# Two experts fixed as the first of two lanes of a mixture-of-experts layer, with the routing chain and the final sums in another order

## The diff under test

Experts 0 and 1 leave the sort: they are the first of lane 0 and of lane 1 whatever their counts (each takes at least one block), and the thresholds that cut the sorted rest into lanes are shifted by their blocks. Their weights are loaded at fixed addresses, expert 0's after the modulation matmuls and expert 1's behind the stores of `h2`. The first loads of the other lanes come in the order 2, 3, 4, lane 2's after `hot_used` and before the wait for `sgu_done`. `shared_gu(2)` is split into three pieces between the small matmuls of the routing chain, `shared_down(0)` goes behind `shared_gu(3)`, and GpSimd's `place_rows(2)` ahead of `shared_mid(2)`. In the final sums the shared expert's columns 0 to 511 are added by one matmul with the identity in place of an addition on VectorE; ScalarE evacuates shared tiles ahead of the diagonal matrices; VectorE's last step of a tile (`finish`) moves into the middle of the next tile's sum.

```diff
@@ -43,6 +43,7 @@
...
 GW = TURNS + 1
+FIXED = 2
 SKIP = 100000.0
@@ -106,6 +107,9 @@
...
         vcode = sb("vcode", [P, NT * TOPK])
+        sortc = sb("sortc", [NE, 2 * NE + 2 + 1 + U])
+        fixed, later = sortc[:, 0:NE + 1], sortc[:, NE + 1:2 * NE + 2]
+        free, fixed_below = sortc[:, 2 * NE + 2:2 * NE + 3], sortc[:, 2 * NE + 3:2 * NE + 2 + U]
         wkf = sb("wkf", [P, NT * TOPK])
@@ -147,6 +151,8 @@
...
         below, above, cuts, laneof = (cols[:, 16 + 8 * i:16 + 8 * i + U - (i < 3)] for i in range(4))
+        pair_units, lead, sofar = (cols[:, 9 + i:10 + i] for i in range(3))
+        shift, thresh = (cols[:, 96 + 8 * i:96 + 8 * i + U - 1] for i in range(2))
         below_sum, step2 = cols[:, 48:48 + U - 1], cols[:, 56:56 + U - 1]
@@ -448,6 +454,13 @@
...
                     sp.dma_start(dst, src).then_inc(item_in[i % NFRONT], 16)
+            def load_fixed(e):
+                for k, name in enumerate(("w_gate", "w_up")):
+                    sp.dma_start(gate_up(e)[:, k], A[name][0, e].rearrange("(p c) n -> p c n", c=KC)).then_inc(w_in[e], 16)
+                sp.dma_start(down(e), A["w_down"][0, e].rearrange("(c p) n -> p c n", c=2)).then_inc(d_in[e], 16)
+
+            sp.wait_ge(mod_done, 6)
+            load_fixed(0)
             for t in range(NT):
@@ -487,19 +500,17 @@
...
             sp.dma_start(shd, A["ws_down"][0].rearrange("(p c) n -> p (c n)", c=2)).then_inc(shd_in, 16)
+            load_fixed(1)
             for s in h2_stored:
...
             sp.wait_ge(steer_ready, 1)
-            for u in (0, 1):
-                fetch_gate_up(0, u)
-                fetch_down(0, u)
+            sp.wait_ge(hot_used, NT)
+            fetch_gate_up(0, 2)
+            fetch_down(0, 2)
             sp.wait_ge(sgu_done, NT)
...
             fetch_down(0, 3)
-            sp.wait_ge(hot_used, NT)
-            fetch_gate_up(0, 2)
-            fetch_down(0, 2)
             fetch_gate_up(0, 4)
@@ -681,9 +692,9 @@
...
                 shared_gate(t)
+            shared_gate(NT - 1)
             shared_out(0)
             shared_y(0)
-            shared_gate(NT - 1)
             shared_out(1)
@@ -729,19 +740,20 @@
...
             act.wait_ge(moe_done, 1)
+            shared_out(2)
             weight_diag(0)
-            shared_out(2)
             shared_y(2)
+            shared_out(3)
             weight_diag(1)
-            shared_out(3)
             shared_y(3)
...
             for t in range(NT):
-                for x in range(2):
-                    act.wait_ge(r_sum, 2 * t + x + 1)
-                    act.activation(sreg[:, 512 * x:512 * x + 512], part(t, 1 - x), ACT.Square, scale=D ** -0.5,
-                                   accum_out=nrm[:, x, 14 + t:15 + t]).then_inc(r_square, 1)
+                for h in range(2):
+                    act.wait_ge(*((r_sum, 2 * t + 1) if h else (r_pe, t + 1)))
+                    need(act, r_square, 2 * t + h - 1)
+                    act.activation(sreg[:, 512 * h:512 * h + 512], part(t, 1) if h else ps[:, 4 + t % 2], ACT.Square,
+                                   scale=D ** -0.5, accum_out=nrm[:, h, 14 + t:15 + t]).then_inc(r_square, 1)
@@ -958,13 +970,15 @@
...
-            def shared_gu(t):
-                pe.wait_ge(*((s_up, t - 1) if t >= 2 else (y_scaled, NT - 1 + t)))
-                pe.wait_ge(h2t_act, t + 1)
-                pe.wait_ge(h2t_dve, t + 1)
-                for k in range(KC):
+            def shared_gu(t, chunks=range(KC)):
+                if 0 in chunks:
+                    pe.wait_ge(*((s_up, t - 1) if t >= 2 else (y_scaled, NT - 1 + t)))
+                    pe.wait_ge(h2t_act, t + 1)
+                    pe.wait_ge(h2t_dve, t + 1)
+                for k in chunks:
                     last = mm(ps[:, t % 2], hT2[:, k, t * P:(t + 1) * P], gu[:, :, k], start=(k == 0), stop=(k == KC - 1))
-                last.then_inc(sgu_done, 1)
+                if KC - 1 in chunks:
+                    last.then_inc(sgu_done, 1)
@@ -1013,9 +1027,11 @@
...
                    start=False, stop=False)
+            shared_gu(2, range(0, 3))
             pe.wait_ge(sort_ready, 2)
...
                 .then_inc(sort_done, 1)
+            shared_gu(2, range(3, 5))
             pe.wait_ge(sort_ready, 3)
@@ -1025,7 +1041,7 @@
...
             last.then_inc(sort_done, 1)
-            shared_gu(2)
+            shared_gu(2, range(5, KC))
@@ -1036,8 +1052,6 @@
...
                 last.then_inc(hot_used, 1)
-            pe.wait_ge(steer_ready, 1)
-            shared_down(0)
@@ -1051,7 +1065,9 @@
...
             last.then_inc(table_spread, 1)
+            pe.wait_ge(steer_ready, 1)
             shared_gu(3)
+            shared_down(0)
             shared_down(1)
@@ -1129,13 +1145,15 @@
...
             for t in range(NT):
-                pe.wait_ge(diag_ready, t + 1)
+                pe.wait_ge(sy_out, t + 1)
                 if t >= 2:
                     pe.wait_ge(r_sum, 2 * t - 2)
+                mm(ps[:, 4 + t % 2], ident, part(t, 0), start=True, stop=False)
+                pe.wait_ge(diag_ready, t + 1)
                 for k in range(TOPK):
...
                         pe.wait_ge(r_in[2 * t + (2 * (k // 4) if t == NT - 1 else 0)], 16)
-                    last = mm(ps[:, 4 + t % 2], diag(t)[:, k], ranks(2 * t)[:, k], start=(k == 0), stop=(k == TOPK - 1))
+                    last = mm(ps[:, 4 + t % 2], diag(t)[:, k], ranks(2 * t)[:, k], start=False, stop=(k == TOPK - 1))
                 last.then_inc(r_pe, 1)
@@ -1156,6 +1174,13 @@
...
             dve.tensor_scalar(iota128[:], iota[:, 0:NH], float(P), None, ALU.mult)
+            row = const[0:NE, C_ROW:C_ROW + 1]
+            dve.tensor_scalar(fixed[:, 0:NE], iota[0:NE, 0:NE], float(FIXED), None, ALU.is_lt)
+            dve.tensor_scalar(free, row, float(FIXED), None, ALU.is_ge)
+            link(dve.tensor_scalar(fixed[:, NE:NE + 1], row, float(FIXED), None, ALU.is_lt))
+            dve.scalar_tensor_tensor(later[:, 0:NE], fixed[:, 0:NE], 1e6, iota[0:NE, 0:NE], ALU.mult, ALU.add)
+            dve.scalar_tensor_tensor(later[:, NE:NE + 1], fixed[:, NE:NE + 1], 1e6, row, ALU.mult, ALU.add)
+            dve.tensor_scalar(fixed_below, iota[0:NE, 1:U], row, fixed[:, NE:NE + 1], ALU.is_gt, ALU.mult)
             codes_ = const[:, C_V:C_V + NT * TOPK]
@@ -1348,29 +1373,33 @@
...
             cnt = ps[0:NE, 5, 0:NE + 1]
-            dve.scalar_tensor_tensor(key[:, 0:NE], cnt[:, 0:NE], 64.0, iota[0:NE, 0:NE], ALU.mult, ALU.subtract)
-            dve.scalar_tensor_tensor(key[:, NE:NE + 1], cnt[:, NE:NE + 1], 64.0, const[0:NE, C_ROW:C_ROW + 1],
-                                     ALU.mult, ALU.subtract)
+            dve.scalar_tensor_tensor(key, cnt, 64.0, later, ALU.mult, ALU.subtract)
             link(dve.tensor_scalar(ni, cnt, float(R - 1), None, ALU.add))
             link(dve.tensor_scalar(ni, ni, 6, None, ALU.logical_shift_right))
-            link(dve.tensor_copy(nf, ni))
+            link(dve.tensor_tensor(nf, ni, fixed, ALU.max))
+            dve.tensor_tensor(pair_units, nf[:, 0:1], nf[:, 1:2], ALU.add)
             dve.tensor_reduce(total, nf[:, 0:NE], AX, ALU.add)
+            dve.tensor_scalar(shift[:, 0:1], nf[:, 0:1], 2.0 * U, None, ALU.mult)
             link(dve.scalar_tensor_tensor(sjunk, key[:, 0:NE], key[:, NE:NE + 1], nf[:, 0:NE], ALU.is_gt, ALU.mult,
...
             link(dve.scalar_tensor_tensor(middle, start_, 2.0, nf[:, NE:NE + 1], ALU.mult, ALU.add))
+            dve.tensor_scalar(shift[:, 1:U - 1], pair_units.broadcast_to([NE, U - 2]), 2.0 * U, None, ALU.mult)
             link(dve.tensor_scalar(middle, middle, float(U), None, ALU.mult))
-            dve.tensor_scalar(below, step2, total, middle, ALU.mult, ALU.is_gt)\
+            link(dve.scalar_tensor_tensor(thresh, step2, total, shift, ALU.mult, ALU.subtract))
+            dve.scalar_tensor_tensor(below, thresh, middle, fixed_below, ALU.is_gt, ALU.add)\
                .then_inc(sort_ready, 1)
...
             dve.tensor_scalar(above, below, -1e6, 1e6, ALU.mult, ALU.add)
+            link(dve.scalar_tensor_tensor(lead, below[:, 0:1], nf[:, 1:2], pair_units, ALU.mult, ALU.subtract))
+            link(dve.tensor_tensor(sofar, start_, lead, ALU.subtract))
             dve.wait_ge(sort_done, 2)
...
             link(dve.tensor_reduce(lane0, cuts, AX, ALU.max))
-            link(dve.tensor_tensor(first_col, start_, lane0, ALU.subtract))
+            link(dve.scalar_tensor_tensor(first_col, sofar, lane0, free, ALU.subtract, ALU.mult))
             link(dve.scalar_tensor_tensor(base_col, lane_, float(GW), first_col, ALU.mult, ALU.add))
@@ -1501,17 +1530,22 @@
...
-            def gated(t):
-
-                for x in range(2):
-                    h = 1 - x
-                    dve.tensor_tensor(ranks(2 * t + h)[:, 0], part(t, h), grow[:, 1, 512 * h:512 * h + 512], ALU.mult)
+            def gate(t):
+
+                dve.wait_ge(r_sum, 2 * t + 1)
```

(21 more changed lines are left out.)

## The program it belongs to

```python
# one layer: x (512 x 1024 latent tokens), ctx (256 context tokens), all float32
hx = modulate(rms_norm(x, g_attn_pre), ...)           # token mixing: Fourier group and differential attention
x = x + mx[2] * rms_norm(concat(fourier_mix(fx), diff_subln(ox)) @ w_out, g_attn_post)
h = modulate(rms_norm(x, g_ffn_pre), mx[3], mx[4])
# mixture of experts: 64 experts of width 256, 8 of them for each token
scores = sigmoid(h @ w_router); sel = scores + router_bias
# the best 4 of 8 groups (by the sum of the two best in each), the best 8 experts within them
wts = scores[idx] / (scores[idx].sum(-1) + 1e-20) * 2.5
routed = sum over the 8 experts e of a token: (silu(h @ w_gate[e]) * (h @ w_up[e])) @ w_down[e] * wts
shared = (silu(h @ ws_gate) * (h @ ws_up)) @ ws_down
x = x + mx[5] * rms_norm(routed + shared, g_ffn_post)
```

## The kernel as it stood

| what | value |
|---|---|
| median of three runs | 1205.64 us (1203.6 to 1209.56) |
| the profiled execution's own time, and its span | 1202.44 us, 1200.4 us |
| TensorE busy | 1080.5 us (90%) |
| VectorE, ScalarE, GpSimd busy | 387.0, 276.6, 420.3 us |
| DMA, mean over the span | 252 GB/s, 302.62 MB |
| gate and up matmuls (L1073), down matmuls (L1102) | 393.9 and 189.9 us busy |
| blocks run (L692, L697: one instruction a block) | 100, that is 20 turns of 5 |
| one block on the chain of waits, mid-loop | 1.73 + 0.26 + 1.88 + 1.72 = 5.59 us |
| first waited-for load on the chain lands, last full block's down matmuls end | 540.49 us, 1123.24 us |
| end of the routed rows' stores on the chain, span's end | 1134.55 us, 1200.4 us |
| DMA rate 507.5 to 524.5 us, and just behind | 87 and 105 GB/s in two slices of 8.5 us, then 409 |

### Its profile

How to read it: one execution, slowest core, us unless ns; L and a number is a source line. 1 busy time by engine, 2 the same in 40 slices (tenths; PEclk the granted TensorE clock), 3 DMA queues, 4 the chain that set the end, 5 groups by cost and what they waited for, 6 DMA issues and landing times.

```text
span 1200.4 us, 21596 instructions
## 1 busy us (share of the span) xinstructions
PE 1080.5 (90%) x6254; PEld 576.7 (48%) x6255; DVE 387.0 (32%) x974; ACT 276.6 (23%) x679; POOL 420.3 (35%) x476
## 2 busy tenths in 40 slices
PE   3799999989998998589999988999899989899683
PEld 3344444447776544345555544554455445455231
DVE  3221100027774234722223222222222322222356
ACT  3111000117774212011222211221122212121230
POOL 2011100003444021244555544555455545455300
PEclk9899999999999999799999999999999999999797
DMA  9931011163001201568999899899999999998195
GB/s 352 381 113 70 16 55 70 70 236 115 0 0 42 100 35 71 210 241 326 364 409 405 347 408 360 331 408 410 408 377 408 408 407 356 408 407 324 40 388 210
DMA packets 81501, 302.62 MB, mean 252 GB/s; under 512 B 16328, under 2 KB 16896, under 8 KB 64832
## 3 DMA queue, kind: packets, MB, share of 16 engines
q1 hardware_dynamic: 60272, 267.82, 56.8%
q0 software_dynamic: 17984, 33.63, 7.6%
q10 hardware_dynamic: 3216, 0.80, 0.3%
HBM read 291.66 MB, written 30.41 MB: 268 GB/s over the span
## 4 chain that ended last, share of the span: by engine, by line
PE 63%; DMA 12%; issue 8%; DVE 8%; SPq 6%; ACT 2%; POOL 1%; DVEq 0%; POOLq 0%; ACTq 0%
PE ps L1073 22%; PE ps L813 15%; PE ps L1102 11%; DMA hreg<-in_w_up 6%; PE ps L950 5%; DVE stat L1239 4%; DMA heap<-in_w_up 3%; DMA heap<-in_w_mod 2%; SPq L457 2%; PE ps L1091 2%; PE ps L761 1%; SPq L461 1%; PE ps L984 1%; PE ps L842 1%; PE ps L966 1%
## 5 line engine op out<-in xcount | busy, mean ns | idle before, releaser
L1073 PE MATMUL ps<-heap,sreg 128*64 128x256 f32 x2560 | 312.4, 387 | 17.2 <-DMA heap<-in_w_up 14.2
L1073 PEld LDWEIGHTS ps<-heap,sreg 128*64 128x64 f32 x2560 | 179.5, 138 | 145.3 <-issue 59.4
L1639 POOL DMA_INDIRECT hreg<-h_rows,take x168 | 170.3, 1014 | 63.7 <-issue 52.9
L1102 PE MATMUL ps<-heap,sreg 128*64 128x512 f32 x800 | 189.9, 596 | 0.5 <-ACT sreg L692 0.5
L1657 POOL DMA_INDIRECT y_rows<-freg,put x100 | 103.8, 1038 | 232.9 <-issue 226.3
L813 PE MATMUL ps<-heap,hreg 128*128 128x512 f32 x416 | 182.2, 592 | 2.3 <-DVE hreg L1198 2.3
L1475 DVE TENSOR_TENSOR sreg<-ps,grow 128x128 f32<-128x128 f32 x100 | 29.2, 292 | 432.1 <-ACT grow L705 432.1
L813 PEld LDWEIGHTS ps<-heap,hreg 128*128 128x128 f32 x416 | 77.3, 190 | 92.1 <-issue 91.1
L697 ACT ACTIVATE freg<-ps 128x512 f32<-128x512 f32 x100 | 59.7, 597 | 149.1 <-PE ps L1102 149.1
L1102 PEld LDWEIGHTS ps<-heap,sreg 128*64 128x64 f32 x800 | 57.4, 137 | 72.5 <-issue 58.2
L1466 DVE STREAM_TRANSPOSE sreg<-hreg 128x512 f32<-128x512 f32 x81 | 90.0, 1111 | 5.0 <-DMA hreg<-h_rows,take 4.2
(11 more groups left out here) (259 smaller groups left out, 983.1 us busy)
## 6 DMA issues: line engine op xcount, KB each, us to landing
heap<-in_w_down SPq DMA_DIRECT2D x63, 1024.0 KB, 14.3
heap<-in_w_gate SPq DMA_DIRECT2D x43, 1024.0 KB, 11.8
heap<-in_w_up SPq DMA_DIRECT2D x43, 1024.0 KB, 14.4
heap<-in_w_mod SPq DMA_DIRECT2D x12, 2048.0 KB, 11.9
hreg<-in_w_gate SPq DMA_DIRECT2D x20, 1024.0 KB
hreg<-in_w_up SPq DMA_DIRECT2D x20, 1024.0 KB
heap<-in_w_in SPq DMA_DIRECT2D x5, 2048.0 KB, 21.1
heap<-y_rows SPq DMA_DIRECT2D x5, 2048.0 KB, 19.2
```

Source lines behind the costliest of these rows:

```text
L1073: last = mm(pair(turnbuf(u))[64 * f:64 * f + 64], xgT[:, turnbuf(u), k], gu[:, :, k, P * f:P * f + P], start=(k == 0), stop=(k == KC - 1))
L1102: last = mm(ybank(turnbuf(u - 1))[64 * n:64 * n + 64], m[:, c], dn[:, c, n * 512:(n + 1) * 512], start=(c == 0), stop=(c == 1))
L1639: pool.indirect_dma_start(xg(u % U)[:, s * 256:s * 256 + 256], None, h2_dram.rearrange("r (q n) -> (r q) n", q=4), bass.IndirectOffsetOnAx ...
```

## On the chip

The kernel now needs 1.4% more time.

The changed kernel took 1222.05 us (median of four runs, 1221.55 to 1223.41) against 1204.74 us before (median of four): a ratio of 1.0138, 95% interval 1.0108 to 1.0168, so about 17 us slower. I had forecast 1185 us.

What follows compares the result with a forecast made beforehand. The prediction took TensorE (5.59 us for each of 100 blocks) and the weight loads to bound the expert loop together. It summed 1205.6 - 13 - 7 = 1185.6 us and predicted 1185 us, 8 times in 10 between 1168 and 1201.

Steps and rivals of the forecast that it cites:

- the rival it named: Expert deal: shifted thresholds make one lane 21 blocks long, all run 21 turns, about 1213 us; slower overall given 0.13.
- its two gains: Expert loop ending 13 us earlier, and 7 us saved in the final sums behind the loop.
- The 19 turns that the prediction held possible: Expert deal: the same deal could as well give 19 turns, and about 1158 us; no separate chance given.
- 5 x 5.59 = 28 us: Expert loop: cost of a 21st turn, five more blocks at TensorE's 5.59 us each.
- The loop ends 10 to 16 us earlier, I take 13: Expert loop: near the DMA limit, with earlier weight loads, it should end 10 to 16 us earlier, 13 taken.
- the first five experts' weights about 15 us sooner: Ahead of the loop: earlier loads for the lanes should complete the first five weights about 15 us sooner.
- TensorE reaches the loop perhaps 6 us sooner: Ahead of the loop: most of GpSimd's wait goes and shared work fills the sort's gaps, perhaps 6 us.
- GpSimd's 6.2 us wait: Ahead of the loop: TensorE's 6.2 us wait for GpSimd's rows, most of which should go.
- I take 7 us: Behind the loop: diagonal matrices leave the shared path, tiles lose additions and hide waits, against identity matmuls and read-back; 7 us.
- the read-back as a cap: Behind the loop: reading back 16.8 MB at about 400 GB/s takes 42 us and caps the tail's gain.

Runs made afterwards that it cites:

- run 21: Not a run's label but a verb: in the changed kernel all lanes run 21 turns in place of 20; 1222.05 us, ratio 1.0138 to the kernel before.

## Looking back

### Why the prediction was wrong: the rival it named came true, and its two gains were too large

**The main cause is the 21st turn.** I forecast 1185 us, 20 us less than before; the change took about 17 us more. Fixing experts 0 and 1 as heads of the first two lanes lets one expert of three blocks fall just inside lane 0 (middle at 19.5 blocks, threshold at 19.6), so lane 0 is 21 blocks long and all five lanes run 21 turns. The profile counts 105 blocks where there were 100. The deal alone, put into the old kernel, made it 2.05% slower; the whole change with thresholds taken from 97.4 in place of 98 blocks, which gives 20 turns, was 0.56% faster than before, where the change as made was 1.38% slower. The failed step of the prediction: its sum kept 20 turns, a term of nothing with no count of blocks behind it, where the turn measured 22 to 25 us. It had the 21st turn as its strongest rival, at 28 us and 1213 us, but gave slower a chance of only 0.13 and left that time outside its range. The trace can't tell the lanes' lengths, but the token counts and the rule can. Of the 64 x 63 ordered pairs of experts that could be fixed, the rule gives 21 turns for 3178 and 20 for 854 (counted from the reference's routing): with 98 blocks on 100 places a worse deal was the likely outcome for a pair taken at random. The 19 turns that the prediction held possible were not: they have 95 places.

**The size of a turn was close.** I had 5 x 5.59 = 28 us. One empty turn added to the old kernel cost 1.82%, 22 us. The blocks themselves cost the full price (29.2 us more from first to last block): they come last, when the weight loads are through, so nothing hides them. But every kernel with 21 turns ended 3.1 us behind VectorE's last operation, and those with 20 turns 7.7 to 7.8 us behind. The difference lies behind the output: in the kernel before no DMA moved anything in the last 5.4 us, in the changed kernel this was so for the last 0.7 us. No run shows what makes it.

**"The loop ends 10 to 16 us earlier, I take 13" was mis-sized, and its mechanism isn't borne out.** With 20 turns and all parts kept, the loop ran 587.1 us in place of 595.2, and it began no sooner behind the router matmuls (55.8 us against 56.1). I had expected the first five experts' weights about 15 us sooner: the last of these loads was issued 8.1 us sooner in the changed kernel, counted from the router matmuls (49.4 us against 57.4). And I had added up DMA time as if that head start were kept. A lane has one buffer, so its next expert can't be loaded until its last block is through; loads made early only fill that one buffer. With another pair, experts 0 and 3, loading their weights early or late differed by 1.2 us in the medians and 0.3% in the ratios, with overlapping intervals. The remaining waits, of up to 4.3 us, come where several lanes take a new expert in the same turn. By the token counts four or five lanes change in turns 6, 10, 14 and 17 of the kernel before (the first turn being 0). Of its nine waits behind the first turn eight fall in just these turns, and the ninth, of 0.98 us, in the block ahead of turn 10. In turn 6, where all five change, TensorE waited 3.66 us until 714.19, 1.68 until 723.25 and 2.69 until 731.75. In the changed kernel the wait in the first turn (3.17 us before) is gone, and its first wait, 4.01 us until 614.48, comes in turn 2, where four lanes change. With experts 0 and 3 fixed there was no wait in the first turn either, with early loads or with late ones. The pair 0 and 3, also with 20 turns, had 30.6 us of such waits and a loop of 603.4 us, and gained nothing (a ratio of 1.0007 to the kernel before).

Many of these waits cost more than their length. In the kernel before, the 16 matmuls behind the wait that ended at 851.75 us took 3.59 us and those behind the one at 970.78 took 3.34 us, where mid-loop they take 1.95 us by the same view:

```profile
851.75 3.59 PE L1073 MATMUL ps<-hreg,sreg 128*64 128x256 f32 x16 [4.08 <-DMA hreg<-in_w_up]
...
851.75:855.34 3.59, 3.59 (x17) 1.96 (x17) 0.00 (x0) 0.00 (x0) 1.00 (x1) 0.53 1.02 418
855.34:860.00 4.66, 4.66 (x36) 2.53 (x37) 1.64 (x4) 1.15 (x3) 0.00 (x0) 1.00 1.02 409
```

The third number from the right is the granted clock of TensorE: 0.53 of full speed behind the wait of 4.08 us (0.56 at 970.78, behind 4.28 us), near the lower of its two levels, 1.2 in place of 2.4 GHz, and 1.00 again from 855.34 us on. The Trainium skill, page "TensorE: Matmul & The Clock Gate", Part 1, says that activity releases the throttle and that an idle array falls to the 1.2 GHz level; the granted clock behind these two waits agrees with it. Not every wait has this cost: in the changed kernel the group behind a wait of 2.85 us (until 1063.14) took 1.95 us.

**"TensorE reaches the loop perhaps 6 us sooner" failed.** The table's matmuls did end 3.9 us sooner (31.0 us behind the router matmuls in place of 34.9), and GpSimd's 6.2 us wait went. But VectorE makes the one-hot tiles for the same matmuls, and it became the wait (7.4 us in three). And `shared_down(0)`, which had stood where TensorE would have waited for the slot table, was moved behind `shared_gu(3)`: TensorE then waited 1.9 us for the table, and both down projections stood in front of the first block. Behind these waits the granted clock was lower too: 0.75 from 510.40 to 521.00 us, against 1.00 from 512.70 to 521.00 in the kernel before, and the 16 shared gate and up matmuls there took 8.72 us in place of 7.13.

**"I take 7 us" for the final sums was over twice too large.** The final sums alone gained 0.25% (0.04 to 0.47%), about 3 us. By the traces the stage from the last routed rows' stores to VectorE's last operation took 57.0 to 57.1 us in the five kernels with the new sums. In the three with the old sums it took 58.1, 59.1 and 61.2 us, the longer the lower the clock granted to the two shared down projections that were still on its chain (9.5 us together at granted clocks of 0.63 and 1.00, 10.6 us at 0.71 and 0.68, 12.6 us at 0.59 and 0.58). The pieces went off the chain as forecast, but read-backs took their place: in the changed kernel the sixth one landed 36.7 us after the first was issued (1161.74 to 1198.41), and in the kernel before VectorE began that tile 37.3 us after it (1134.81 to 1172.06), so it was hardly behind the data. What VectorE saves on the first two tiles turns into waiting; only what is saved behind that landing counts. I had named the read-back as a cap, but took 42 us for all 16.8 MB of it, and not when the sixth read comes. The Trainium skill, page "DMA: Bandwidth & Descriptors", section "Rules for kernel authors", advises to issue a DMA early and wait on it late; here all the reads need the last routed rows to be stored first, and no run tried to begin them sooner.

**Sum.** Forecast: -13 - 7 = -20 us. By the ratios: +22 to +25 for the turn (empty turn, deal alone), -3 for the final sums, and -4 to -5 for the rest. That gives +14 to +18, and 17 was measured. The rest was never run alone: it is what the final sums leave of the 0.56% and the 0.7%.

### What to carry to other kernels

Where all lanes run as long as the longest, work out the lanes' lengths from the data before costing anything else: here one unit of rounding cost 1.8 to 2%, more than all other parts of the change gained. A head start of transfers is worth only the wait that it removes: here, with one buffer for each lane, the kernel waited again at the first turn in which several lanes reloaded. And when the engine that is waited for is relieved, look for the one that ends just behind it (here VectorE behind GpSimd, and the read-backs behind VectorE) before counting the whole wait as gain.

### What the runs showed of the hardware that I had not expected

Whether a wait for weights lowers TensorE's clock behind it was not settled by its length alone: behind 4.08 us of idling the granted clock was 0.53, and 16 matmuls took 3.59 us; in the changed kernel it was 0.55 and they took 3.39 us behind a wait of 2.35 us, but 1.00 and 1.95 us behind one of 2.85 us. The same kernel's time goes with the clock that TensorE is granted: thirteen runs of the kernel before on one chip lay between 1204.39 us (mean granted clock 0.970) and 1212.89 us (0.957). This spread of 8.5 us is larger than the 0.56% (7 us) that the whole change gained without its extra turn.
